# Sample attention with the probabilities held still, the branch factors moved to the outputs, and halves that alternate in the prompt attention

## The chip, the cores and the metric

The kernel runs on one core of one Trainium2 chip. The metric is the device time of one launch in microseconds (us). All arithmetic is fp32. TensorE (PE) multiplies, VectorE (DVE) does element-wise work and reductions, ScalarE (ACT) does functions and copies, GpSimd (POOL) does the convolution and some transfers, SyncE (SP) issues most transfers.

## The reference, cut to what matters

One decoder layer runs for a prompt of 256 tokens and for 8 samples of 8 tokens with a cache of 2048. The part that is changed is the attention (8 query heads, 2 key/value heads of width 64), which has three branches:

```
u = x @ w_in                                        # conv, q, k/v, gates, retention
k_cmp, v_cmp = mean over blocks of 64 cached rows   # branch 1
p_cmp = masked_softmax(q k_cmp - slope*dist);  o_cmp = p_cmp @ v_cmp
imp   = p_cmp summed over the 4 heads of a group    # picks 16 blocks of 64
p     = masked_softmax(q k_sel - slope*dist);  o_sel = p @ v_sel       # branch 2
p     = masked_softmax(q k_win - slope*dist);  o_win = p @ v_win       # branch 3
o     = g0*o_cmp + g1*o_sel + g2*o_win              # sigmoid gates, one per head and token
masked_softmax(s) = exp(s - max) / sum of exp       # over the allowed positions
```

Beside it stand a causal convolution of width 31 and a retention (two prompt chunks of 128 tokens, one of the 64 sample tokens). All three are multiplied by `w_out` and normed. A mixture of 32 experts (4 per token, up 1024x2048, down 1024x1024) follows.

## The kernel before

There is no scheduler: each engine has its program written out, and semaphores join them. PSUM has 8 banks; `jobs()` numbers every use of a bank, and job n waits until job n - 8 has been freed. `full(job)` waits until PE has filled a bank, `freed(job)` until a reader has emptied it.

The stages are: projection (23 weight tiles); row transposes; **sample attention** in four pairs of samples (`p` = 0 to 3); **prompt attention** in 8 steps (`n`, two query blocks `qi` of 128 tokens, 4 pairs of heads); retention and convolution; the output product; router; experts.

Sample attention, for pair `p`: PE writes scores (`sample_scores`, rows 0-63 of a bank for the first sample and 64-127 for the second), `add_bias` on DVE adds the distance tables and puts all 2688 columns into `S` (576 of the window, 2112 of the blocks, the sample's own rows last in each group). `compressed` makes the block probabilities, PE multiplies them with a constant (`sample_importance`), and `select` picks blocks, adds the mask to 2048 columns (L1457), takes the maximum (L1458) and releases the exponential on ACT (`exp_s`). `factor` on DVE makes gate / sum, and `scale_s` on ACT multiplies `S` with it. PE then transposes `S` in 22 blocks of 128 columns (`pt`), ACT and DVE copy them into `PT`, and `sample_output` multiplies: values stationary (128x128), 64 columns of `PT` moving, 22 products per sample, the second sample after the first.

Pages come from HBM by a table: SP reads page numbers in a register loop and issues 16 transfers a sample (L405), one window transfer a sample (L415). The pages for samples 4 to 7 may be issued only after `batch_means` = 8, that is after DVE's `cache_means(7)`, because they reuse that memory. `cache_means(6)` and `(7)` come behind `select(0)` on DVE.

Prompt attention, at step `n`: PE does the scores of the next two heads (`prompt_scores`: 64 rows of the array each, head group 0 with both its products, then head group 1), the outputs of the step before (`prompt_output`: group 0 writes PSUM rows 0-63, then group 1 rows 64-127), and the transposes. Retention has the same shape: two halves `z`, one after the other.

Of the kernel before, what the change touches and what calls it, by code (L numbers as in the profile page):

```python
# [117 lines left out]
def jobs():  # L118
# [5 lines left out]
    for p in range(4):  # L124
        out += [("pt", p, q) for q in range(6)]
# [5 lines left out]
    out += [("pcv",)] + [("pc", qi, g) for qi in range(2) for g in range(2)]  # L131
# [21 lines left out]
def build(nc, A, O):  # L153
# [11 lines left out]
    with ctx:  # L165
# [105 lines left out]
        S, Qbd, Vnew = su.take(2688), su.take(NB, 64), su.take(128)  # L271
# [68 lines left out]
        s_max, s_exp, s_fac, s_scaled = sem("s_max"), sem("s_exp"), sem("s_fac"), sem("s_scaled")  # L340
# [196 lines left out]
        def _(pe):  # L537
# [80 lines left out]
            def sample_output(p, b2):  # L618

                job, cols, b = ("o", p), half[b2], 2 * p + b2  # L620
                out = ps(job)[:, cols]
                mm(out, vcr[0:32, b2], PT[0:32, 21, cols], True, False)
                for t in range(21):
                    v = (win[:, b % 4, 1, t * 128:t * 128 + 128] if t < 4 else
                         Vnew if t == 4 else sel_slot[b][:, t - 5, 1])
                    last = mm(out, v, PT[:, t, cols], False, t == 20)
                return last

# [37 lines left out]
            def prompt_scores(qi, hh):  # L666
                i, g = hh % 4, hh // 4
                gp = slice(g * 64, g * 64 + 64)
                Kq = 128 * (qi + 1)
                job = ("ps", qi, hh)  # L670
                open_bank(pe, job)
                q = uT[gp, TQ + i, qi * 128:qi * 128 + 128]
                mm(ps(job)[:, 0:Kq], q, uT[gp, TSK, 0:Kq], True, True)
                close(mm(ps(job)[:, 256:256 + Kq], q, uT[gp, TWK, 0:Kq], True, True), job)

# [10 lines left out]
            prompt_scores(0, 4)  # L686
# [129 lines left out]
            for p in range(4):  # L816
                freed(pe, ("o", p))
# [1340 lines left out]
```

## Time and profile before

| what | value |
|---|---|
| times, 3 runs | 1485.47 us median, 1483.6 to 1494.07 |
| profiled execution | 1482.04 us, span 1480.4 us |
| PE busy | 1349.9 us (91%) |
| DVE, ACT, POOL busy | 523.0, 225.3, 247.7 us |
| moved by DMA | 488 MB |

Most of the span (from about 460 us) is the expert stage; the change touches the stretch from about 130 to 350 us. Busy shares over the whole span therefore say little here, and the views below are those of single stretches. Shapes are written as (partitions x elements); a stationary operand 128*64 has 128 rows and 64 columns. In this trace one fp32 product appears as two PE records, one fp32 transpose as one.

### The profile page before, as it was taken

The page shows a single profiled execution, that of the slowest core. Times are in us where ns is not written, and L with a number is a line of the kernel's source. Part 1 is how long each engine was busy: PE and PEld are TensorE (multiplying, and loading weights), DVE is VectorE, ACT ScalarE, POOL GpSimd, SP SyncE. Part 2 cuts the span into 40 slices and gives each one's busy share as a digit, 9 for nine tenths or more (in the row PEclk, how much of TensorE's full clock was granted, in tenths as well). Part 3 has the DMA queues.
Part 4 walks back from the last instruction along what each step waited for, and adds up shares of the span by engine and source line. Part 5 has one row for each costly group of instructions (what it writes and reads, how often), then busy time and mean ns, then how long its engine had stood idle before and what let it go on. Part 6 is the DMA issues. An engine that isn't in the chain of part 4 may idle for free.

```text
span 1480.4 us, 20460 instructions
## 1 busy us (share of the span) xinstructions
PE 1349.9 (91%) x6319; PEld 581.2 (39%) x6320; DVE 523.0 (35%) x985; ACT 225.3 (15%) x384; POOL 247.7 (17%) x384
## 2 busy tenths in 40 slices
PE   5996578778998899999999999999999999999972
PEld 3674467464443233333333333333333333333320
DVE  0147754757564122223232223222133222232333
ACT  0012322532111010111011111111011101111102
POOL 5405989840030000000000000000000000000000
PEclk9998788677989999999999999999999999999986
DMA  9995374253437999999999999999999999999971
GB/s 351 369 295 165 103 242 159 87 139 120 195 128 283 415 417 418 416 406 416 418 408 395 409 415 411 396 396 417 404 407 382 418 418 405 374 417 418 417 299 37
DMA packets 118869, 488.00 MB, mean 330 GB/s; under 512 B 17585, under 2 KB 42754, under 8 KB 84946
## 3 DMA queue, kind: packets, MB, share of 16 engines
q1 hardware_dynamic: 102674, 449.33, 76.8%
q0 software_dynamic: 10160, 23.91, 4.9%
q10 hardware_dynamic: 5984, 14.11, 2.7%
q8 instruction: 28, 0.46, 0.1%
q14 instruction: 23, 0.19, 0.0%
HBM read 494.20 MB, written 9.47 MB: 340 GB/s over the span
## 4 chain that ended last, share of the span: by engine, by line
PE 80%; DVE 7%; DMA 4%; SPq 3%; issue 3%; ACTq 1%; ACT 1%; DVEq 0%; POOL 0%; POOLq 0%
PE psum L539 74%; PE psum L542 6%; SPq L405 2%; DMA early<-in_w_down 2%; DMA arena<-in_w_in 1%; DMA arena<-in_w_up 1%; ACTq L1095 1%; DVE arena L1361 1%; DVE arena L1332 1%; SPq L472 0%; DVE arena L1510 0%; DVE arena L1506 0%; SPq L402 0%; DVE arena L1457 0%; DVE arena L1458 0%
## 5 line engine op out<-in xcount | busy, mean ns | idle before, releaser
L539 PE MATMUL psum<-arena 128*64 128x512 f32 (+11 forms) x2862 | 645.0, 527 | 44.8 <-DMA arena<-in_w_in 18.3
L539 PE MATMUL psum<-early,arena 128*64 128x512 f32 (+1 forms) x1928 | 456.7, 601 | 7.9 <-issue 6.8
L539 PEld LDWEIGHTS psum<-arena 128*64 128x64 f32 (+5 forms) x2862 | 273.6, 159 | 382.8 <-issue 323.6
L539 PEld LDWEIGHTS psum<-early,arena 128*64 128x64 f32 (+1 forms) x1928 | 148.7, 141 | 281.5 <-issue 276.9
L1916 DVE SCALAR_TENSOR_TENSOR arena<-psum,arena 128x1024 f32<-128x1024 f32 (+1 forms) x96 | 122.8, 1280 | 233.4 <-PE psum L539 233.4
L2043 POOL DMA_INDIRECT arena<-h_dram,arena x32 | 31.7, 992 | 908.1 <-PE psum L542 841.6
L542 PE MATMUL psum<-arena 128*128 128x128 f32 (+4 forms) x797 | 120.2, 299 | 41.2 <-ACT arena L1132 32.6
L1902 DVE COPY arena<-arena 128x3 f32 (+1 forms) x32 | 5.4, 169 | 419.1 <-ACT y_part L1260 419.1
L542 PEld LDWEIGHTS psum<-arena 128*128 128x128 f32 (+4 forms) x797 | 94.0, 150 | 106.2 <-issue 92.7
L539 PE MATMUL psum<-y_part 64*128 64x512 f32 (+1 forms) x444 | 122.0, 639 | 11.7 <-DVE arena L1916 5.4
L2005 POOL TENSOR_SCALAR arena<-arena,conv_w 128x256 f32<-128x256 f32 (+1 forms) x120 | 84.3, 703 | 11.8
L1255 ACT ACTIVATE arena<-psum 128x1024 f32<-128x1024 f32 x27 | 27.6, 1023 | 364.2 <-PE psum L539 364.2
L539 PEld LDWEIGHTS psum<-y_part 64*128 64x128 f32 (+1 forms) x444 | 31.5, 170 | 98.1 <-issue 98.1
L2006 POOL TENSOR_TENSOR arena<-arena 128x256 f32<-128x256 f32 (+1 forms) x120 | 67.4, 562 | 10.0
L1361 DVE TENSOR_REDUCE arena<-early 128x32 f32<-128x2048 f32 x16 | 35.8, 2279 | 93.7 <-DMA early<-in_pages 93.7
L1260 ACT ACTIVATE y_part<-psum 128x512 f32<-128x512 f32 x37 | 21.6, 597 | 237.0 <-PE psum L539 237.0
L1869 DVE TENSOR_TENSOR arena<-psum,arena 128x512 f32<-128x512 f32 x37 | 25.6, 691 | 70.5 <-issue 45.2
L1332 DVE COPY arena<-psum 128x128 f32<-128x128 f32 (+5 forms) x62 | 26.6, 441 | 31.3 <-PE psum L542 16.8
L1276 ACT ACTIVATE arena<-arena 128x512 f32<-128x512 f32 x27 | 17.0, 631 | 112.2 <-DVE arena L1876 112.2
L1230 ACT ACTIVATE arena<-psum 128x1024 f32<-128x1024 f32 x32 | 32.7, 1022 | 7.1 <-PE psum L542 7.1
L1252 ACT ACTIVATE arena<-psum 128x2048 f32<-128x2048 f32 x5 | 9.4, 1878 | 134.2 <-PE psum L539 134.2
L1880 DVE SCALAR_TENSOR_TENSOR arena<-arena 128x512 f32<-128x512 f32 (+1 forms) x32 | 24.8, 776 | 3.6
(219 smaller groups left out, 565.2 us busy)
## 6 DMA issues: line engine op xcount, KB each, us to landing
early<-in_w_up SPq DMA_DIRECT2D x128, 1024.0 KB, 14.1
arena<-in_w_up SPq DMA_DIRECT2D x128, 1024.0 KB, 12.8
arena<-in_w_down SPq DMA_DIRECT2D x64, 1024.0 KB, 12.6
early<-in_w_down SPq DMA_DIRECT2D x64, 1024.0 KB, 13.8
early<-in_pages SPq DMA_DIRECT2D x160, 128.0 KB, 3.0
arena<-in_w_in ACTq DMA_DIRECT2D x23, 512.0 KB, 7.0
arena<-in_pages POOLq DMA_DIRECT2D x32, 128.0 KB, 7.1
early<-in_pages POOLq DMA_DIRECT2D x32, 128.0 KB, 6.6
```

The costliest lines, as they stand in the source:

```text
L405: eng.dma_start(dst[:, bass.ds(k * 1024 + n * 256, 256)], A["pages"][bass.ds(page, 1), :, part * 256:part * 256 + 256].rearrange("a p n -> ...
L539: return TE.matmul(out, lhsT, rhs, start=start, stop=stop, skip_group_check=True)
L542: return TE.transpose(out, in_, ident[0:in_.shape[0], 0:in_.shape[0]])
L1230: SE.activation(x_sb.rearrange("p (a k) n -> p a (k n)", a=2), psum[:, 6:8, :], ACT.Copy).then_inc(x_ready, 1)
L1255: SE.activation(hidden[:, 0].rearrange("p (b n) -> p b n", b=2), psum[:, 0:2, :], ACT.Copy).then_inc(hu_ready, 1)
L1332: last = VE.tensor_copy(dst, src)
L1361: last = VE.tensor_reduce(cm[:, b, kind].rearrange("p (a b) -> p a b", b=2), cmp_slot[:, b % 2, :, kind].rearrange("p a (b s) -> p a b s", ...
L1869: VE.tensor_tensor(gg[:, :, cols], turned[:, :, 0:HALF], bias[:, 0].unsqueeze(2).to_broadcast([128, 8, HALF]), ADD)
L1916: return VE.scalar_tensor_tensor(out=a, in0=psum[0:M, at:at + 2, :], scalar=gate_now[0:M, m], in1=a, op0=MUL, op1=ADD)
L2005: seen(GE.tensor_scalar(tmp, src(t), conv_w[:, k, t:t + 1], None, MUL))
L2006: seen(GE.tensor_tensor(dst, dst, tmp, ADD))
L2043: pool.indirect_dma_start(out=xg, out_offset=None, in_=h_dram, in_offset=bass.IndirectOffsetOnAxis(ap=listed[:, i:i + 1] if i else slots[: ...
```

## The change

What it does:
- `sample_output` is turned: the 64 columns of `PT` of one sample are stationary, the values (128 columns) move. The two samples alternate. Results have queries in rows, so the three branches get 128 columns each of the bank of `("o", p)`: window at 0, chosen blocks at 128, compressed at 256. The sample's own rows `Vnew` become two tiles (window half, chosen half, the rest zero), so there are 23 products per sample instead of 22.
- `scale_s` is gone. `factor` stores into `fac_pair`, and `combine_output` on DVE applies it to the results (three instructions of 128x128 from PSUM); `turn_output` on PE transposes the sum into a new job `oT`, and `take_output` copies it as before.
- In `select` the mask addition and the maximum are one instruction with an accumulator, and the 64 own columns get a reduction of their own ahead of it.
- In `prompt_scores`, `prompt_output`, and retention (`att`, `ro`, `ri`) products of the two halves alternate.

```diff
-        out += [("pt", p, q) for q in range(6)]
+        out += [("pt", p, 0)] + ([("oT", p - 1)] if p else []) + [("pt", p, q) for q in range(1, 6)]
...
-            def sample_output(p, b2):
-                job, cols, b = ("o", p), half[b2], 2 * p + b2
-                out = ps(job)[:, cols]
-                mm(out, vcr[0:32, b2], PT[0:32, 21, cols], True, False)
-                for t in range(21):
...
-                    last = mm(out, v, PT[:, t, cols], False, t == 20)
+            def part_of_output(p, values, begin, end):
+                for n in range(begin, end):
+                    v, rows, t = values[n]
+                    for b2 in range(2):
+                        last = mm(ps(("o", p))[half[b2], 128:256], PT[rows, t, half[b2]], v(b2), n == 0, n == len(values) - 1)
...
+            def turn_output(p):
+                freed(pe, ("o", p))
+                open_bank(pe, ("oT", p))
+                close(turn(ps(("oT", p))[:, 0:128], o_rows), ("oT", p))
...
-                    pe.wait_ge(s_scaled, 2 * p + (1 if q == 0 else 2))
+                    pe.wait_ge(s_exp, 2 * p + (1 if q == 0 else 2))
...
+                    if p and q == 0:
+                        turn_output(p - 1)
...
-                sample_output(p, 0)
+                sample_output(p, window_values(p), 0)
+                sample_output(p, [(lambda b2: vcr[0:32, b2], slice(0, 32), 21)], 2)
+                chosen = chosen_values(p)
                 if p < 3:
+                    part_of_output(p, chosen, 0, 8)
                     sample_importance(p + 1)
-                close(sample_output(p, 1), ("o", p))
-                if p < 3:
+                    close(part_of_output(p, chosen, 8, 17), ("o", p))
                     sample_values(p + 1)
+                else:
+                    close(part_of_output(p, chosen, 0, 17), ("o", p))
+            turn_output(3)
...
+                for b2, t in enumerate((TSK, TWK)):
+                    for g in range(2):
+                        gp = slice(g * 64, g * 64 + 64)
+                        last = mm(ps(pair[g])[:, 256 * b2:256 * b2 + Kq], uT[gp, TQ + i, tokens], uT[gp, t, 0:Kq], True, True)
...
                 for g in range(2):
-                    m = 2 * n + g
-                    gp = slice(g * 64, g * 64 + 64)
                     freed(pe, ("ppt", qi, i + 4 * g))
...
+                for b2 in range(2):
+                    for k in range(qi + 1):
+                        for g in range(2):
+                            last = mm(out[g], kvR[:, k, 3 + 2 * b2, g * 64:g * 64 + 64], PTp[:, (2 * n + g) % 4, b2 * (qi + 1) + k], False,
                                       b2 == 1 and k == qi)
...
-                job = ("ri", z)
-                open_bank(pe, job)
-                for hh in (z, z + 2):
-                    for b in range(NB):
+                open_bank(pe, ("ri", z))
+            for hp in range(2):
+                for b in range(NB):
+                    for z in range(2):
+                        job, hh = ("ri", z), 2 * hp + z
...
-                scale_s(p, 0)
                 exp_s(p, 1)
-                scale_s(p, 1)
...
+            VE.memset(Vnew[64:128, 0], 0.0)
+            VE.memset(Vnew[0:64, 1], 0.0)
...
-                seen(VE.tensor_tensor(blocks, blocks, selb.unsqueeze(2).to_broadcast([128, 32, 64]), ADD))
-                seen(VE.tensor_reduce(mx[:, 2:3], S[:, 576:2688], AX, MAXOP))
-                VE.tensor_scalar(nmx[:, 2:3], mx[:, 2:3], -1.0, None, MUL).then_inc(s_max, 1)
+                seen(VE.tensor_reduce(mx[:, 2:3], S[:, 576:640], AX, MAXOP))
+                seen(VE.tensor_tensor_reduce(blocks, blocks, selb.unsqueeze(2).to_broadcast([128, 32, 64]), 1.0, mx[:, 2:3], ADD, MAXOP, mx[:, 3:4]))
+                VE.tensor_scalar(nmx[:, 2:3], mx[:, 3:4], -1.0, None, MUL).then_inc(s_max, 1)
...
+            def combine_output(p):
+                job = ("o", p)
+                full(dve, job)
+                seen(VE.tensor_scalar(o_rows, ps(job)[:, 0:128], fac_pair[:, p, 0:1], None, MUL))
+                seen(VE.scalar_tensor_tensor(out=o_rows, in0=ps(job)[:, 128:256], scalar=fac_pair[:, p, 1:2], in1=o_rows, op0=MUL, op1=ADD))
+                VE.tensor_tensor(o_rows, ps(job)[:, 256:384], o_rows, ADD).then_inc(bank_free[bank(job)], 1)
...
             for p in range(4):
-                factor(p, 1)
...
+                factor(p, 1)
                 if p < 3:
                     add_bias(p + 1)
                     compressed(p + 1)
                     select(p + 1)
...
+                combine_output(p)
+            take_output(3)
```

PE from the outputs of pair 2 to the first prompt job, before. Here 128x64 is a value product of the sample attention, the first 128x32 is `sample_importance(3)`, the L542 rows are transposes, the row 4x128 is `pcv`.

```order
L539 MATMUL psum<-arena 128x64 x6
L539 MATMUL psum<-arena,early 128x64 x16
L539 MATMUL psum<-arena 128x32
L539 MATMUL psum<-arena 128x64 x6
L539 MATMUL psum<-arena,early 128x64 x16
L542 MATMUL psum<-arena 32x128 x2
L542 MATMUL psum<-arena 128x128 x21
L542 MATMUL psum<-arena 32x128
L539 MATMUL psum<-arena 128x64 x44
L542 MATMUL psum<-arena 4x128
```

The same stretch of PE now:

```order
L540 MATMUL psum<-arena 64x128 x12
L540 MATMUL psum<-early,arena 64x128 x16
L540 MATMUL psum<-arena 128x32
L540 MATMUL psum<-early,arena 64x128 x16
L540 MATMUL psum<-arena 64x128 x2
L543 MATMUL psum<-arena 32x128 x2
L543 MATMUL psum<-arena 128x128 x22
L543 MATMUL psum<-arena 32x128
L540 MATMUL psum<-arena 64x128 x46
L543 MATMUL psum<-arena 128x128
L543 MATMUL psum<-arena 4x128
```

Ahead of `sample_importance(3)` stood 22 products and now 28; behind it 22 and now 18. The last pair has 46 products instead of 44, and one transpose stands between them and `pcv`.

DVE from the end of `select(3)` to the first work of the prompt, before (L1457 to L1459 are mask, maximum and its negation; L1492 the copies of an output; L1465 to L1467 the factor; L1332 the copies of transposes):

```order
L1457 TENSOR_TENSOR arena<-arena 128x2048
L1458 TENSOR_REDUCE arena<-arena 128x1
L1459 TENSOR_SCALAR arena<-arena 128x1
L1492 COPY arena<-psum 64x4x16 x2
L1465 TENSOR_SCALAR arena<-arena 128x1
L1466 RECIPROCAL arena<-arena 128x1
L1467 TENSOR_SCALAR arena<-arena 128x1
L1332 COPY arena<-psum 128x512 x2
L1332 COPY arena<-psum 128x128
L1332 COPY arena<-psum 32x128
L1492 COPY arena<-psum 64x4x16 x2
```

And now (L1484 to L1486 are maximum of the own columns, the fused instruction with its accumulator read, and the negation; L1499 to L1501 `combine_output`; L1509 the copies of an output; L1357 those of transposes; the last three rows ahead of the end are `combine_output(3)`):

```order
L1484 TENSOR_REDUCE arena<-arena 128x1
L1485 ISA arena<-arena 128x2048
L1485 ISA arena 128x1
L1486 TENSOR_SCALAR arena<-arena 128x1
...
L1357 COPY arena<-psum 32x128
L1492 TENSOR_SCALAR y_part<-arena 128x1
L1493 RECIPROCAL y_part<-y_part 128x1
L1494 TENSOR_SCALAR y_part<-y_part,arena 128x1
L1499 TENSOR_SCALAR arena<-psum,y_part 128x128
L1500 SCALAR_TENSOR_TENSOR arena<-psum,y_part,arena 128x128
L1501 TENSOR_TENSOR arena<-psum,arena 128x128
L1509 COPY arena<-psum 64x4x16 x2
```

The factor has moved behind the copies of the transposes, and three instructions from PSUM have come ahead of the output's copies.

## Rows read from the trace of the kernel before

**Rows 1.** Stretches: us; busy of PE, PEld, DVE, ACT, POOL; clock; DMA share; GB/s.

```profile
130.00:176.00 46.00, 26.72 (x173) 19.10 (x174) 38.52 (x82) 11.54 (x18) 41.63 (x49) 0.74 0.36 100
...
363.00:400.00 37.00, 37.00 (x120) 16.67 (x119) 15.41 (x32) 5.35 (x11) 0.00 (x0) 1.00 0.48 169
...
480.00:1400.00 920.00, 914.01 (x4280) 311.37 (x4276) 246.29 (x337) 105.74 (x125) 28.68 (x29) 1.00 1.01 408
```

**Rows 2.** The chain that ended last, sample attention: start us, us, what.

```profile
155.26 4.40 DVE arena L1361 x2
...
218.04 10.23 PE psum L539 x73
...
230.50 2.30 DVE arena L1457
232.82 2.37 DVE arena L1458
235.40 2.16 ACT arena L1126 x2
238.21 2.06 ACT arena L1132
240.41 3.60 PE psum L542 x18
...
244.72 10.42 PE psum L539 x88
```

**Rows 3.** Timeline: SP's last 32 pages, and DVE's copy of the importance in pair 3.

```profile
187.50 25.26 SPq L405 DMA_DIRECT2D arena<-in_pages  x32
...
228.30 0.19 DVE L1448 COPY arena<-psum 128x30 f32<-128x30 f32 x1 [2.31 <-PE psum L539]
```

**Rows 4.** Timeline of PE at full clock: records with 64 stationary columns.

```profile
161.50 1.36 PE L539 MATMUL psum<-arena 128*64 128x512 f32 x12
...
301.18 1.09 PE L539 MATMUL psum<-arena,y_part 128*64 128x128 f32 x8
...
391.30 7.09 PE L539 MATMUL psum<-arena 128*64 128x512 f32 x32
```

**Rows 5.** The chain: output product, 128 stationary and 512 moving columns.

```profile
362.80 27.70 PE psum L539 x64
```

**Rows 6.** Groups by line: busy us, mean ns of one, idle before.

```profile
L1417 DVE TENSOR_TENSOR arena<-psum,arena 128x128 f32<-128x128 f32 x4 | 1.1, 280 | 0.0
```

**Rows 7.** The chain through the prompt attention.

```profile
280.95 5.33 PE psum L539 x20
...
307.29 4.28 PE psum L539 x20
...
313.60 5.04 PE psum L539 x20
```

**Rows 8.** Stretches of the prompt attention and the retention, columns as in the first group.

```profile
281.00:287.30 6.30, 6.30 (x26) 3.84 (x26) 5.12 (x16) 3.79 (x15) 5.12 (x14) 0.50 0.01 1
...
294.00:300.00 6.00, 6.00 (x45) 4.41 (x45) 5.36 (x15) 2.97 (x9) 4.81 (x14) 0.95 0.01 3
...
338.00:344.00 6.00, 6.00 (x60) 5.80 (x59) 5.01 (x17) 0.41 (x2) 0.00 (x0) 0.50 0.01 3
```

**Rows 9.** The chain in the retention: `ri` on PE, then DVE's state.

```profile
338.27 6.65 PE psum L539 x64
...
348.02 0.75 DVE early L1635
```

**Rows 10.** Timeline of POOL's convolution and of PE's transposes of its result.

```profile
145.95 2.19 POOL L2006 TENSOR_TENSOR arena<-arena 128x256 f32<-128x256 f32 x1
...
149.25 0.72 POOL L2006 TENSOR_TENSOR arena<-arena 128x256 f32<-128x256 f32 x1
...
303.23 0.32 POOL L2006 TENSOR_TENSOR arena<-arena 128x64 f32<-128x64 f32 x1
...
321.35 0.44 PE L542 MATMUL psum<-arena 128*128 128x128 f32 x2
```

More of the change, by code:

```diff
@@ L130, in jobs @@
             out += [("imp", p + 1), ("vc", p + 1)]
-    out += [("pcv",)] + [("pc", qi, g) for qi in range(2) for g in range(2)]
+    out += [("oT", 3), ("pcv",)] + [("pc", qi, g) for qi in range(2) for g in range(2)]
     out += [("ps", 0, 0), ("ps", 0, 4)] + [("pct", qi, g) for qi in range(2) for g in range(2)]
@@ L270, in build @@
         su = Cut(U0 + 11 * NT, C0)
-        S, Qbd, Vnew = su.take(2688), su.take(NB, 64), su.take(128)
+        S, Qbd, Vnew, o_rows = su.take(2688), su.take(NB, 64), su.take(2, 128), su.take(128)
+        fac_pair = er.take(4, 2)
         ru = Cut(U0 + 11 * NT, C0)
@@ L745, in _ @@
                 for z in range(2):
-                    job = ("att", c, z)
-                    open_bank(pe, job)
-                    for hh in (z, z + 2):
-                        last = mm(ps(job)[0:M, hh * 128:hh * 128 + M], uT[head(hh), TRK + hh // 2, tok(c)],
-                                  uT[head(hh), TRQ + hh // 2, tok(c)], True, True)
-                    close(last, job)
+                    open_bank(pe, ("att", c, z))
+                for hh in range(RH):
+                    job = ("att", c, hh % 2)
+                    last = mm(ps(job)[0:M, hh * 128:hh * 128 + M], uT[head(hh), TRK + hh // 2, tok(c)],
+                              uT[head(hh), TRQ + hh // 2, tok(c)], True, True)
+                    if hh >= 2:
+                        close(last, job)
                 if c == 1:
@@ L758, in _ @@
                 for z in range(2):
-                    job = ("ro", c, z)
-                    open_bank(pe, job)
+                    open_bank(pe, ("ro", c, z))
                     freed(pe, ("att", c, z))
-                    for hh in (z, z + 2):
-                        out = ps(job)[0:M, hh * 64:hh * 64 + 64]
-                        last = mm(out, attT[0:M, hh, 0:M], rvR[0:M, c, hh * 64:hh * 64 + 64], True, c != 1)
-                        if c == 1:
-                            last = mm(out, q_dec[head(hh), hh // 2], S1[head(hh), hh // 2], False, True)
-                    close(last, job)
+                for hp in range(2):
+                    for z in range(2):
+                        hh = 2 * hp + z
+                        last = mm(ps(("ro", c, z))[0:M, hh * 64:hh * 64 + 64], attT[0:M, hh, 0:M], rvR[0:M, c, hh * 64:hh * 64 + 64], True, c != 1)
+                        if hp and c != 1:
+                            close(last, ("ro", c, z))
+                    if c == 1:
+                        for z in range(2):
+                            hh = 2 * hp + z
+                            last = mm(ps(("ro", c, z))[0:M, hh * 64:hh * 64 + 64], q_dec[head(hh), hh // 2], S1[head(hh), hh // 2], False, True)
+                            if hp:
+                                close(last, ("ro", c, z))
                 if c < 2:
@@ L785, in _ @@
             for z in range(2):
-                job = ("ri", z)
-                open_bank(pe, job)
-                for hh in (z, z + 2):
-                    for b in range(NB):
+                open_bank(pe, ("ri", z))
+            for hp in range(2):
+                for b in range(NB):
+                    for z in range(2):
+                        job, hh = ("ri", z), 2 * hp + z
                         last = mm(ps(job)[0:64, hh * 64:hh * 64 + 64], q_wide[head(hh), hh // 2, b],
                                   s_in[head(hh), hh // 2, b], b == 0, b == NB - 1)
-                close(last, job)
+                        if hp and b == NB - 1:
+                            close(last, job)
             for hp in range(2):
@@ L1477, in _ @@
                 if p:
-                    full(dve, ("o", p - 1))
+                    take_output(p - 1)
                 for q in (1, 3):
```

69 lines of the change are left out of this document (35 added, 34 removed).

## The prediction

> **What bounds the kernel now.** I read the stretches first. From 480 to 1400 us the DMA share is 1.01 and PE is busy 914 of 920 us: the experts' weights fill the queues, and nothing in that stage is touched. What the change earns must be earned before it; it then moves the whole stream forward, for the first weights are released by banks of the output product. From 130 to 176 us neither PE (26.7 of 46 us) nor DMA (0.36) is full: there the kernel is a chain of handovers [rows 1].
>
> Next the chain that ended last. It leaves pair 0 through DVE's means of the cache (L1361, ending at 159.7 us) and comes back to PE at 218.04 for the scores of pair 3 [rows 2]. Between them SP issues pages; the last 32 take it 25.26 us without a pause [rows 3], so its end moves with its start. What becomes faster inside pairs 1 and 2 is hidden by SP. Only two parts of the sample attention count: what stands ahead of `cache_means(7)`, and what follows 218.04.
>
> **The change, part by part.** The sum is made against the profiled execution, 1482.0 us, which lies 3.4 us under the median of the runs.
>
> *Ahead of the page stream.* Mask and maximum take 2.30 + 2.37 us in pair 3, and alike in pair 0 [rows 2]. The fused instruction is not in the trace. Its lower bound is one pass over the same 2048 columns, 2.3 us; its upper bound two, 4.7. I take one pass, since reducing (L1458) runs at the rate of adding (L1457), plus 0.35 us for the reduction of 64 columns and the accumulator read: gain 2.0 (bounds 2.3 and 0). Pair 0's factor leaves this place (0.5 us, three tiny steps), two clears of 64x128 come in (0.3 us). Gain 2.2 us, and the scores of pair 3 start at 215.8.
>
> *Value products of pair 3.* Before, 88 records took 10.42 us, 0.118 each [rows 2]. Now there are 92 with 64 stationary and 128 moving columns, and the samples alternate between the column halves. No row has this mix. With the same shape in one half only, 8 records take 1.09 us, 0.136 each. With 512 moving columns and alternating halves, 32 records take 7.09 us, 0.222 each [rows 4], where a record of the whole array takes 27.70/64 = 0.433 [rows 5]: alternation halves the cost. A third row has 12 records in 1.36 us; 4 are window scores of 512 columns (0.89 us together), so the 8 short ones cost 0.06 each [rows 4]. I take 0.065, near half of 0.136: 92 x 0.065 = 6.0 us, gain 4.4. Bounds: 0.060 (gain 4.9) and 0.136 (12.5 us, loss 2.1).
>
> Here the Trainium skill speaks against the change. "TensorE: Matmul & The Clock Gate", Part 3, The mechanism, says that a weight load overlaps products in flight only when the row group differs, and two column halves share all rows. By that rule every record would pay for its load as well, and the sum would be that of rival 1; by the row it is the one below. The trace does not agree with the rule: at 0.222 us a record, the alternating halves leave no room for a load.
>
> *From the scores of pair 3 to the choice of blocks.* The copy of the importance has waited 2.31 us for PE [rows 3], which is inside the first 22 products of pair 2. Now 28 stand ahead, each cheaper: 56 x 0.065 = 3.6 us against 44 x 0.118 = 5.2. Gain 1.6 us, all within that wait. At 0.136 a record it would be a loss of 2.4.
>
> *Mask, exponential, scaling of pair 3.* The same 2.0 us from the fused step. Then PE waits no longer for factor and scaling: the exponential ends at 237.56, the transposes began at 240.41. Gain 2.85 us [rows 2]. What is late next is the exponential itself; `combine_output(2)` lies beside it on DVE (three steps of 0.28 us [rows 6] against 2.16), so the transpose `oT` of pair 2 does not wait longer than the others.
>
> *The new tail of pair 3.* PE must wait for `combine_output(3)`: 3 x 0.28 us by L1417, which also reads 128x128 from PSUM [rows 6], 1.1 us with handovers, and then one transpose, 0.4 us with its start. Loss 1.5 us. `pcv` and all prompt work are queued on PE behind this wait; on ACT and DVE the first prompt steps wait for PE.
>
> Sum up to `pcv`: 2.2 + 4.4 + 1.6 + 2.0 + 2.85 - 1.5 = **11.5 us**. With the bad bounds (fused step 4.0 less, products 6.5 and 4.0 less) it is a loss of 3, with the good ones a gain of 13.
>
> *Prompt loop.* In the early steps PE is the late engine at half clock: 5.33 us for scores and outputs of a step [rows 7], with DVE busy 5.12 of 6.30 us [rows 8]. An output record there costs about 0.25 us (5.04/20 [rows 7]); 12 of them at half the price save 1.5 us, of which DVE, late next, gives back 0.5: gain 1.0 in each of three steps. The later steps are DVE's (busy 5.36 of 6.00 us, clock 0.95 [rows 8]): 0. The tail has two outputs of 20 records (4.28 and 5.04 us [rows 7]). Half their price is 2.2 and 2.5 us, but PE now waits for both heads' copies before the first product, 0.7 us each, and the first output then meets ACT's scaling of the last heads, where its gain mostly ends. Gain 2.0. Sum **5.0 us**, bounds 1 (half of the tail) and 6.5. The scores gain little: their two groups partly overlapped already.
>
> *Retention.* `ri` has 64 records in 6.65 us at half clock [rows 8, 9], one row half after the other. Alternating they should take 3.5. DVE is busy 5.01 of 6.00 us beside it [rows 8] and has four short steps of 0.3 to 0.75 us left up to the end of L1635, now at 348.8 [rows 9]: from 344.1, by when it is through with the norms, these end at 346.6. Gain 2.2 us. Lower bound 0, if weight loads set the pace. `att` and `ro` wait for DVE on both sides: 0. Sum **2.2 us**.
>
> *Cover.* PE transposes the convolution at 321.35; POOL ends it at 303.55. Of these 17.8 us I use 16.5 [rows 10]. POOL would be late next and caps the gain at 17.8 + 2.2 = 20.
>
> Total 11.5 + 5.0 + 2.2 = 18.7: 1463.3 us in a profiled execution and, 3.4 higher, **1467 us** as a median.
>
> **The rivals.**
> 1. *The halves don't overlap.* A record costs 0.136, as in one half alone. Value products 6.5 us worse, those ahead of the importance 4.0 worse, the prompt's outputs 4.5, `ri` 2.2: 1.5 gained, **1484**. For it: no row has this shape; against it, the rows of 512 columns and of the short scores [rows 4]. The Trainium skill's rule on weight loads, named above, leads to this case.
> 2. *The fused step takes two passes or more.* It then gives nothing in pairs 0 and 3: 18.7 - 4.0 = 14.7, **1471**. For it: the trace does not have the instruction. At three passes (7 us) 10 are left, 1475.
> 3. *The clock.* PE has less to do, so its granted clock may stay at the low one of its two levels (1.2 GHz) past 294 us, where it is 0.95 now [rows 8], and through the start of the value products. The later steps become PE's (1 us each for three), the products lose 1 to 3 us: 18.7 - 4 to 6, **1471 to 1473**. For it: it is at 0.50 in two of the three stretches of [rows 8].
> 4. *Slower.* The same low level goes on through the output product: its 64 records take 27.70 us at clock 1.00 [rows 1, 5], at 1.2 GHz they would take 55. 18.7 gained, 27.7 lost: **1495**. It decides once more than 19 us of work at the full clock falls to the low level. Against it: PE does not pause there, before or now.
> 5. *POOL's convolution ends later.* One of its products took 2.19 us instead of 0.72 beside L1457 [rows 10]; more of DVE's work with two operands now falls beside it. With 5 us of such delays the cap is 15: **1470**.
>
> **How the numbers follow.** Chances: my forecast (1461 to 1471) 0.55, rival 1 0.12, rivals 2 and 3 together 0.20, rival 4 0.05, rival 5 0.08. The range of 1459 to 1478 begins 0.4% under POOL's cap of 1465, the spread of runs, and leaves out rivals 1 and 4. About 1% (15 us) is what a measurement of this kernel can tell from no change. Faster by more, under 1470.6: the forecast but for its edge, a third of rivals 2 and 3, half of rival 5: 0.62. Slower by more: 0.07, rival 4 and bad ends of rival 1. The rest is 0.31.
>
> **What would show it.** In the profile after, the scores of pair 3 start near 215.8; the fused instruction takes 2.3 to 2.5 us; PE goes from the exponential to the transposes with no gap; the 92 records end within 6.5 us; PE waits 1.0 to 1.5 us ahead of the last `oT`; `pcv` stands near 243.5; PE waits under 1 us for the convolution; `ri` takes under 4 us; the expert stage is as long as before. The prediction is wrong if those records take over 0.1 us, if the fused step takes over 4, or if PE's lead at `pcv` does not reach the output product.

## The result and the profile after

| | before | after |
|---|---|---|
| median of 10 runs each | 1488.42 us (1478.66 to 1494.07) | 1468.15 us (1464.39 to 1469.53) |
| ratio after / before | | 0.9866, 95% interval [0.9839, 0.9894] |
| profiled execution: time, span | 1482.04, 1480.4 | 1469.43, 1467.7 |
| first products of the prompt (64 stationary, 4 moving columns) start | 255.19 | 248.80 |
| output product starts | 362.80 | 351.33 |
| last `w_down` arrives | 1425.2 | 1412.7 |

The kernel is 1.3% faster, and 1467 was forecast. But the two profiled executions lie only 12.6 us apart and the two medians 20.3, and the forecast for the profiled execution was 1463.3. So the number came out better than its steps; both differences are followed up below.

The chain that ended last through the sample attention, after (start us, us, what), against [rows 2]:

```profile
157.72 0.53 DVE arena L1389
...
212.55 4.16 DMA arena<-in_windows
216.85 10.72 PE psum L540 x86
229.10 0.36 DVE arena L1482
229.74 2.65 DVE arena L1485 x2
232.63 1.94 issue
234.90 4.09 PE psum L543 x18
239.70 7.52 PE psum L540 x92
247.32 0.36 DVE arena L1499
247.70 0.36 DVE arena L1500
248.43 0.44 PE psum L543 x2
248.87 2.76 PE psum L540 x32
```

Adding and taking the maximum (2.30 + 2.37 us before) are one row of 2.65. From the exponential the chain goes straight to the transposes (L543), and behind the 92 records of value products stands the new tail. The timeline has what the chain hides (SP, then PE, then DVE; in square brackets the idle time before and what ended it):

```profile
185.91 26.43 SPq L406 DMA_DIRECT2D arena<-in_pages  x32
...
216.85 8.47 PE L540 MATMUL psum<-arena 128*64 128x512 f32 x56 [6.49 <-DMA arena<-in_windows]
...
234.90 4.07 PE L543 MATMUL psum<-arena 128*128 128x128 f32 x18 [0.88 <-ACT arena L1158]
239.70 7.50 PE L540 MATMUL psum<-arena 128*64 128x128 f32 x92 [0.73 <-DVE arena L1357]
...
248.43 0.44 PE L543 MATMUL psum<-arena 128*128 128x128 f32 x2 [1.24 <-DVE arena L1501]
...
227.59 0.19 DVE L1475 COPY arena<-psum 128x30 f32<-128x30 f32 x1 [0.73 <-PE psum L540]
```

PE is through with pair 2 earlier and now stands idle for 6.49 us ahead of pair 3's scores, where before the transposes of pair 2 ended just ahead of them. (x56 counts records; a product is two.) The granted clock behind such pauses is in the third column from the right of these stretches (scores; transposes; value products; the experts' stage last, columns as in [rows 1]):

```profile
216.80:225.30 8.50, 8.45 (x58) 5.14 (x58) 4.99 (x12) 0.87 (x2) 7.49 (x12) 0.81 1.03 442
232.60:239.60 7.00, 4.49 (x19) 3.76 (x19) 3.19 (x10) 4.08 (x6) 6.27 (x9) 0.58 0.76 321
239.70:247.20 7.50, 7.50 (x92) 6.59 (x92) 0.42 (x3) 0.00 (x0) 6.77 (x9) 0.72 0.01 2
...
480.00:1400.00 920.00, 914.37 (x4285) 312.09 (x4281) 250.20 (x343) 106.41 (x125) 28.71 (x29) 1.00 1.01 410
```

The value products start at the low of the two levels (1.2 GHz) and rise to the high one (2.4 GHz) on the way: 0.72 on the mean. The experts' stage looks as before [rows 1].

Timeline of the retention (PE: transposes of the convolution, then `ri`) and of POOL beside the fused step of pair 0:

```profile
312.87 0.69 PE L543 MATMUL psum<-arena 128*128 128x128 f32 x2
...
328.95 3.57 PE L540 MATMUL psum<-early 64*64 64x64 f32 x61
...
146.29 2.72 POOL L2043 TENSOR_TENSOR arena<-arena 128x256 f32<-128x256 f32 x1
...
304.73 0.32 POOL L2043 TENSOR_TENSOR arena<-arena 128x64 f32<-128x64 f32 x1
```

`ri` took 6.65 us before [rows 9]. PE does not wait for the convolution, which ends at 305.05, 7.8 us ahead of its transposes.

### The profile page after: what moved, and what is told of

It is laid out like the page before. It is cut to its first block, busy times and chain, and to the rows that moved or that the text cites. A ratio compares the mean times of both kernels' runs of the same rounds, so it can differ in the third digit from the quotient of the medians.

```text
span 1467.7 us, 20530 instructions
## 1 busy us (share of the span) xinstructions
PE 1323.4 (90%) x6339; PEld 554.5 (38%) x6340; DVE 520.0 (35%) x1003; ACT 214.0 (15%) x376; POOL 248.9 (17%) x384
## 4 chain that ended last, share of the span: by engine, by line
PE 78%; DVE 8%; DMA 5%; SPq 4%; issue 3%; ACTq 1%; ACT 1%; DVEq 0%; POOL 0%; POOLq 0%
PE psum L540 72%; PE psum L543 5%; DMA early<-in_w_down 3%; SPq L406 2%; DMA arena<-in_w_in 1%; DVE arena L1357 1%; SPq L473 1%; ACTq L1127 1%; DVE arena L1547 1%; DVE arena L1386 1%; DVE arena L1543 1%; DVE arena L1485 0%; SPq L403 0%; DMA arena<-in_windows 0%; ACTq L1126 0%
## 5 line engine op out<-in xcount | busy, mean ns | idle before, releaser
L540 PE MATMUL psum<-arena 128*64 128x512 f32 (+9 forms) x2878 | 634.2, 532 | 66.5 <-DMA arena<-in_w_in 18.2
L540 PE MATMUL psum<-early,arena 128*64 128x512 f32 (+2 forms) x2056 | 462.5, 578 | 10.8 <-issue 6.6
L540 PEld LDWEIGHTS psum<-arena 128*64 128x64 f32 (+2 forms) x2878 | 263.6, 159 | 404.7 <-issue 351.7
L540 PEld LDWEIGHTS psum<-early,arena 128*64 128x64 f32 (+1 forms) x2056 | 154.3, 140 | 283.0 <-issue 272.7
L543 PE MATMUL psum<-arena 128*128 128x128 f32 (+5 forms) x801 | 123.3, 301 | 30.6 <-ACT arena L1158 9.2
L540 PE MATMUL psum<-y_part 64*128 64x512 f32 (+1 forms) x444 | 122.0, 639 | 11.7 <-DVE arena L1953 5.6
L543 PEld LDWEIGHTS psum<-arena 128*128 128x128 f32 (+5 forms) x801 | 94.7, 150 | 98.7 <-issue 76.8
L1357 DVE COPY arena<-psum 128x128 f32<-128x128 f32 (+5 forms) x62 | 26.1, 434 | 22.4 <-PE psum L540 11.3
```

Of the source, the lines that this page charges most:

```text
L540: return TE.matmul(out, lhsT, rhs, start=start, stop=stop, skip_group_check=True)
L543: return TE.transpose(out, in_, ident[0:in_.shape[0], 0:in_.shape[0]])
L1357: last = VE.tensor_copy(dst, src)
```

## Experiments

Marks quoted below are start times of the same instructions in each profiled execution. Ratios are against runs of the kernel before that were timed beside the experiment.

**1. Sample attention alone** (`sample_only`, an edit of the changed kernel): the prompt and the retention as before, each half for itself. An excerpt of the diff:

```diff
-                for b2, t in enumerate((TSK, TWK)):
-                    for g in range(2):
...
+                mm(ps(job)[:, 0:Kq], q, uT[gp, TSK, 0:Kq], True, True)
+                close(mm(ps(job)[:, 256:256 + Kq], q, uT[gp, TWK, 0:Kq], True, True), job)
...
```

> The sample attention as changed (values moving, factors on the outputs, fused mask and maximum); prompt and retention in the order of before. If the gains of the parts add up (my theory), pcv comes at 248.6 us as in the changed kernel and the span is 5 to 6 us longer than its 1467.7: the prompt loses its 2 and the retention its 3.5. Rival: the prompt's gain comes from the clock and the waits that the sample part leaves, not from alternation; then the span is that of the changed kernel within 1.5 us.

Measured: 1473.76 us median of 6 (1469.91 to 1476.53), 0.9913 [0.9874, 0.9952]. The prompt's first products start at 245.21, 10.0 us earlier than before. The value products of pair 3 here ran at the full clock:

```profile
215.07 9.07 PE L540 MATMUL psum<-arena 128*64 128x512 f32 x56 [4.35 <-DMA arena<-in_windows]
...
238.07 5.54 PE L540 MATMUL psum<-arena 128*64 128x128 f32 x92 [0.75 <-DVE arena L1349]
```

0.060 us a record: the good bound of the forecast. The same instructions in the full change took 7.50, so what differs there is the clock.

The expected marks did not come. The prompt starts 3.4 us earlier than expected, and the span is only 3.1 us longer than after's (1470.8 against 1467.7), not 5 to 6. The output product starts at 351.96, only 0.7 behind after; but ahead of the first expert product PE waits 10.12 us, where after waits 3.78, as every other profiled kernel with the new sample attention does:

```profile
454.33 9.12 PE L540 MATMUL psum<-early,arena 128*64 128x512 f32 x32 [10.12 <-issue]
```

So the 5.6 us between the two medians hold more than the alternation, if the timed runs had that wait too. What alternation does in the prompt is seen in a stretch of its later steps, `sample_only` first, then after (their prompts start 3.6 us apart, so the steps in it are not quite the same):

```profile
280.00:295.00 15.00, 15.00 (x74) 10.69 (x72) 11.20 (x31) 7.02 (x23) 12.18 (x32) 0.63 0.01 2
```

```profile
280.00:295.00 15.00, 12.70 (x84) 8.65 (x84) 13.61 (x41) 9.20 (x29) 12.11 (x32) 0.61 0.01 2
```

PE is busy 12.70 instead of 15.00 of 15 us, and DVE, at 13.61 instead of 11.20, is now the fuller engine there.

**2. Alternating halves in prompt and retention alone** (`halves_only`, an edit of the kernel before): the sample attention as before. An excerpt of the diff:

```diff
-                mm(ps(job)[:, 0:Kq], q, uT[gp, TSK, 0:Kq], True, True)
...
+                for b2, t in enumerate((TSK, TWK)):
+                    for g in range(2):
...
```

> Only the alternation in prompt and retention; the sample attention is that of before. If the parts add up, pcv stays at 255.0, the transposes of the convolution come 2 us earlier than 321.35 and the output product 5.5 us earlier than 362.80: span 1475. Rival: alternation gains nothing there because DVE bounds those steps: the output product at 361 to 363, span 1479 to 1481.

Measured: 1485.08 us median of 10 (1475.01 to 1488.18), 0.9966 [0.9935, 0.9997]. From the convolution's transposes to the output product it takes 38.6 us instead of 41.45, so the retention's part stands alone. But this execution showed something that the first profile of before did not have:

```profile
247.47 19.58 PE L539 MATMUL psum<-arena 32*128 32x64 f32 x88 [0.73 <-DVE arena L1340]
```

The unchanged value products of pair 3 took 19.58 us instead of 10.42 [rows 2], so neither expectation can be read off against the first profile: the output product starts at 367.51 and the span is 1485.6. Against `before_third` (experiment 9), whose value products ran at the same low clock, the output product comes 3.8 us earlier (5.5 expected) and the end 3.8.

**3. Mask and maximum apart** (`unfused`): the change with the two old instructions.

```diff
-                seen(VE.tensor_tensor_reduce(blocks, blocks, selb.unsqueeze(2).to_broadcast([128, 32, 64]), 1.0, mx[:, 2:3], ADD, MAXOP, mx[:, 3:4]))
...
+                seen(VE.tensor_tensor(blocks, blocks, selb.unsqueeze(2).to_broadcast([128, 32, 64]), ADD))
+                seen(VE.tensor_reduce(mx[:, 2:3], S[:, 576:2688], AX, MAXOP))
...
```

> The changed kernel with mask and maximum as two instructions again. If the fused step's 2.0 us count once ahead of the pages and once in pair 3, pcv comes 4.0 us later (252.6) and the span is 1471.7. Rival: the lead at the page stream is lost to SP's own pace, so that only pair 3's counts: pcv at 250.6 to 251.

Measured: 1474.04 us, one execution, 4.6 over the profiled after. Here are DVE's rows of pair 3, first apart, then fused:

```profile
233.09 2.45 DVE L1484 TENSOR_TENSOR arena<-arena 128x2048 f32<-128x2048 f32 x1
235.57 2.35 DVE L1485 TENSOR_REDUCE arena<-arena 128x1 f32<-128x2112 f32 x1
```

```profile
229.48 0.22 DVE L1484 TENSOR_REDUCE arena<-arena 128x1 f32<-128x64 f32 x1
229.74 2.63 DVE L1485 CUSTOM_DVE_ANT_1 arena<-arena 128x2048 f32<-128x2048 f32 x1
232.30 0.08 DVE L1485 DVE_READ_ACCUMULATOR2_ANT arena<- 128x1 f32 x1
```

4.83 us from start to end against 2.90: one pass, and a gain of 1.9 where 2.0 was forecast. In pair 0, from the start of the step to the end of the means, it is 14.09 us apart and 12.16 fused, again 1.9. The scores of pair 3 started at 219.68, 2.8 later than with the fused step; 0.6 of it comes from a pair 0 that started later in this execution. The first products of the prompt start at 252.39, 3.6 later (4.0 expected), though the value products took 5.54 us here instead of 7.50. So the step counts twice, in pair 0 through the page stream and in pair 3, as far as one execution can tell.

**4 and 5. Samples in turn** (`sample_in_turn`, and `in_turn_timed`, the same kernel timed): 64 stationary columns, but one sample after the other.

```diff
-                for n, (v, rows, t) in enumerate(values):
-                    for b2 in range(2):
+                for b2 in range(2):
+                    for n, (v, rows, t) in enumerate(values):
```

> The changed kernel, but the value products of the first sample all stand before those of the second, in each part. If alternation of the column halves is what makes a record cheap, the 92 records of pair 3 take 92 x 0.136 = 12.5 us or more (7.5 now), the importance of pair 3 comes 2 to 4 us later, and pcv at 255 to 258. Rival: the shape alone (64 stationary columns) makes them cheap; then they stay at 7.5 to 8.5 us and pcv at 249.

> The same kernel as the one in which the samples' value products don't alternate, now timed. Theory: a record costs 0.104 us in place of 0.060 at full clock, so that the median is 4 us above that of the changed kernel, 1472; its single run at 1467.7 had luck with the clock. Rival: products in turn keep PE busy, so that the clock stays at its full level and the loss is made up: 1467 to 1469.

Measured: 1467.67 us in a single execution, then 1471.48 as median of 4 (1470.42 to 1473.24), 0.988 [0.9826, 0.9934], against 0.9866 for the change. The rows of the single one, and the stretch that holds them, at a granted clock of 1.00:

```profile
236.65 2.16 PE L543 MATMUL psum<-arena 128*128 128x128 f32 x18 [0.97 <-ACT arena L1158]
239.60 9.54 PE L540 MATMUL psum<-arena 128*64 128x128 f32 x92 [0.80 <-DVE arena L1357]
...
236.00:250.00 14.00, 11.70 (x110) 10.89 (x110) 3.26 (x10) 2.44 (x6) 12.63 (x16) 1.00 0.41 171
```

The 92 records lie between what was expected (12.5) and what the rival had (7.5 to 8.5). At the same clock a record costs 0.104 in turn and 0.060 alternating, where the old form cost 0.118. So, given the turned form, the alternation carries 4.0 of 4.9 us, and the turned operands alone 0.9. Part of the 4.0 can be given back. In this execution PE kept its clock in turn (transposes 2.16 us instead of 4.07), and the whole was no slower than after's executions; in the profiled one of the four timed runs (1473.24) the transposes took 3.58 and the value products again 9.54. The prompt's first products start at 250.74 and 252.65 in turn, at 248.80 and 247.62 alternating. By the medians alternation is worth 3.3 us, by the ratios 2.1, and the intervals overlap: the size of its part in the time is indicated, not shown.

**6 and 7. Work in PE's waits** (`before_warm`, `warm_pair3`). The kernel before with six products of 128x512, whose result nothing uses, in the wait ahead of pair 3's transposes; and the changed kernel with six such products ahead of pair 3's scores and three ahead of its transposes.

```diff
...
+                    if p == 3 and q == 1:
+                        idle_products(job, 6)
```

```diff
...
+                    if p == 3 and q == 0:
+                        open_bank(pe, ("oT", 2))
+                        idle_products(("oT", 2), 3)
...
+                if p == 2:
+                    open_bank(pe, ("sw", 3, 0))
+                    idle_products(("sw", 3, 0), 6)
```

> The kernel before, with six products of 128x128 by 128x512 whose results nobody reads, put on PE into the wait ahead of pair 3's transposes. Theory: the times of the kernel before spread from 1476 to 1494 because the 88 value products of pair 3 find the clock at either level (10.4 us in its own profile, 19.6 in the run with only the halves changed). With PE busy in the wait they take 10.4 us always, the transposes 2.3 instead of 3.6 to 4.1, and the median falls by 5 to 8 us to about 1482. Rival: the spread comes from elsewhere (SP's pace, the experts' stream); then the median stays at 1487 to 1489.

> The changed kernel with such products in two waits of PE: six ahead of the scores of pair 3, three ahead of the transpose of pair 2's output. Theory: the scores of pair 3 take 5 us less than 9, the transposes 2.3 instead of 4.1 and the 92 value products 5.5 instead of 7.5: pcv 3 to 5 us earlier, median 1463 to 1465. Rival: the products put in delay the scores or the transpose, or the clock is not what costs there: 1467 to 1470.

Measured: `before_warm` 1486.2 us median of 10 (1476.14 to 1491.74), 0.9969 [0.9934, 1.0004]; `warm_pair3` 1468.37 of 4 (1468.1 to 1471.15), 0.9868 [0.9813, 0.9922]. The expected medians, about 1482 and 1463 to 1465, did not come. Of the ten runs of `before_warm` four took 1476 to 1482 us and six 1485 to 1492, so the spread stayed, though in its profiled run the value products took 10.42 us. In `warm_pair3` the transposes and the value products took what was expected, and the scores less than in after, though more than expected:

```profile
215.46 7.47 PE L540 MATMUL psum<-arena 128*64 128x512 f32 x56 [1.68 <-DMA arena<-in_windows]
...
232.44 2.16 PE L543 MATMUL psum<-arena 128*128 128x128 f32 x18 [0.97 <-ACT arena L1169]
235.40 5.54 PE L540 MATMUL psum<-arena 128*64 128x128 f32 x92 [0.80 <-DVE arena L1368]
```

The prompt started at 242.55, 6.2 us ahead of after, and the output product at 344.90, 6.4 ahead. The added products can have made 4.8 of the 6.2: the scores of pair 3 already came 1.4 earlier, 0.9 of it from pair 0, where both kernels are alike. The span is only 1.2 shorter. Of the 6.4, 5.5 are left at the first expert product, 4.0 where the last expert's products could begin. The timelines show where most of the rest went; `warm_pair3`, then after:

```profile
1387.07 9.72 PE L540 MATMUL psum<-early,arena 128*64 128x512 f32 x32 [3.69 <-issue]
```

```profile
1387.28 1.94 PE L540 MATMUL psum<-early,arena 128*64 128x512 f32 x8
1391.09 5.37 PE L540 MATMUL psum<-early,arena 128*64 128x512 f32 x24 [1.88 <-issue]
```

```profile
1383.00:1397.00 14.00, 10.31 (x38) 3.33 (x38) 4.06 (x8) 0.64 (x2) 0.00 (x0) 0.76 1.01 416
```

```profile
1383.00:1397.00 14.00, 12.12 (x60) 4.80 (x56) 4.05 (x8) 1.23 (x2) 0.00 (x0) 1.00 1.01 419
```

With the DMA queues full (1.01), both kernels wait there. The warm one is 4.0 us ahead, waits 3.69 ahead of all 32 products, and runs them at a clock of 0.76 (`warm_pair3` is the first stretch, after the second); after has eight of them behind it, waits 1.88, and runs the rest at 1.00. Both end these 32 records within 0.4 us of each other, at 1396 to 1397. What ended the wait is named only "issue"; that it was the arrival of weights is my reading of the full queues, not shown.

**8 to 10. The same kernels again** (`before_again`, `before_third`, `after_again`): no edit, one more execution each of before, before and after.

> The kernel before, unchanged, profiled a second time. Its runs so far fall into two groups, 1476 to 1483 and 1489 to 1494 us, and its profiled execution (1482.0) is of the first. If the groups differ in how pair 3's value products were clocked, an execution of the second group shows them at about 19.6 us instead of 10.42, as halves_only showed them, everything after them 9 us later, and the same times everywhere else. The rival, that the groups part elsewhere, shows value products of about 10.4 us at 1489 or more, and the 9 us between two other marks. An execution of the first group would repeat the marks of the profile within 1 us.

> The kernel before, unchanged, a third execution, so that one of each group is likely: the same expectations as for the second. What is compared are the starts of pair 3's scores (216.75), of the convolution's transposes (321.35), of the output product (362.8), of the expert products (458.17) and the end.

> The changed kernel, unchanged, profiled a second time: if its low clock between 216 and 247 us follows from the same waits each time, pair 3's scores again take 8.3 to 8.6 us and its value products 7.3 to 7.7, and the output product starts within 1 us of 351.3. If the clock there is chance, one of these differs by over 2 us, and the end moves with it by up to 5.

Measured: 1478.31, 1491.02 and 1467.53 us. The two executions of before, both on one chip, agree up to the value products of pair 3, which they start 1.0 us apart (timeline of each, then the stretch from 246 us of each with its clock, 0.99 and 0.50):

```profile
246.26 10.43 PE L539 MATMUL psum<-arena 32*128 32x64 f32 x88 [0.73 <-DVE arena L1332]
```

```profile
247.26 19.57 PE L539 MATMUL psum<-arena 32*128 32x64 f32 x88 [0.73 <-DVE arena L1332]
```

```profile
246.00:260.00 14.00, 13.49 (x129) 12.95 (x129) 2.35 (x21) 0.27 (x1) 12.64 (x16) 0.99 0.21 69
```

```profile
246.00:260.00 14.00, 13.27 (x60) 12.47 (x59) 0.53 (x3) 0.60 (x1) 12.63 (x16) 0.50 0.00 1
```

9.1 of the 12.7 us between them arise in this one group of records, 2.2 in the prompt; the output products start 12.5 us apart and the ends 12.7. Of 29 timed runs of before that stood beside experiments 1 to 10, 7 took 1476 to 1483 us and 22 took 1485 to 1494. Those runs have no trace, but each has its mean granted clock. With the 7 runs beside experiment 11 they part by it: the 11 runs up to 1485.04 us have 0.937 to 0.944, the 25 slower ones 0.928 to 0.936. That it is this group of records each time is shown for one execution of before and one of `halves_only`, and the times fill the range between 1483 and 1489 too, so two clean groups they are not. `after_again` repeats after:

```profile
216.24 8.22 PE L540 MATMUL psum<-arena 128*64 128x512 f32 x56 [6.92 <-DMA arena<-in_windows]
...
238.47 7.55 PE L540 MATMUL psum<-arena 128*64 128x128 f32 x92 [0.73 <-DVE arena L1357]
```

Its output product starts at 349.74, 1.5 earlier, where I had written within 1 us, and the scores are 0.1 us under the expected 8.3; the value products are as expected.

**11. Work in two waits of before** (`before_warm_two`): six idle products ahead of the transposes of pair 2 as well as of pair 3.

```diff
-                    if p == 3 and q == 1:
+                    if p >= 2 and q == 1:
```

(The diff is against `before_warm`.)

> The kernel before, with six more products (128 stationary, 512 moving columns, result not used) in each of two waits of PE, ahead of the transposes of pair 2 and of pair 3. before_third took 19.57 us for pair 3's value products at the low clock and ended at 1491.0, before_again 10.43 and 1478.3. If PE's pauses of 6 us in pairs 2 and 3 decide together which clock the value products get, the runs lose their second group: all within 1474 to 1482, a median near 1477, ratio to before 0.991. The rival, that it is decided elsewhere (what PE did before pair 2, or after pair 3), keeps both groups, and the median stays at 1485 to 1489 as before_warm had it (1486.2).

Measured: 1480.82 us median of 4 (1479.75 to 1482.67), 0.9966 [0.9927, 1.0006], beside 7 runs of before from 1478.46 to 1492.15. None of the four runs is slow, and their mean clocks are all 0.941 to 0.944; four are few, since 2 of the 7 runs of before beside them were under 1483 too. In the profiled one (1480.99) the value products took 10.42 us. The median is 3.8 us over what I expected, and the trace has a place for that: the output product starts at 360.26, 2.5 ahead of before, but PE then waits 9.16 us ahead of the first expert product, instead of 3.36 to 3.39 in the three executions of before, the same place as in `sample_only`:

```profile
461.93 9.63 PE L539 MATMUL psum<-early,arena 128*64 128x512 f32 x32 [9.16 <-issue]
```

What PE waits for there is not shown. With one pause filled (`before_warm`) the slow runs had stayed. That the pauses of PE in pairs 2 and 3 together decide at which clock these products run is so indicated, not settled, and why one execution of before falls on one side and the next on the other stays open.

## Why the prediction was right, and where its steps were not

The time (1467 against 1468.15) and the side were right, but that was in part luck: two errors cancelled. The sum of 18.7 us was 6.1 too large for the profiled execution (1463.3 against 1469.43), and the median, put 3.4 over it, lies 1.3 under it. A gain of 12.6 us in the profiled execution is what rival 3, the clock, had (12.7 to 14.7). Step by step, with profiled executions against each other:

- *Ahead of the page stream, forecast 2.2.* **Right where it arises, but it did not reach pair 3 in this pair of executions.** From the start of pair 0's step to the end of the means it is 12.1 and 12.2 us in the two executions of after and 14.6 to 14.8 in all three of before. But the step itself started 1.0 later in the profiled after (146.08 against 145.12; 145.12 to 146.62 in the executions of before), so the means end only 1.6 us earlier, at 158.24. SP's last 32 pages then take 26.43 us instead of 25.26 [rows 3]; `before_again` has 26.29, so that is spread and not the change. Last, DVE gets the first bank at 220.14 instead of 219.25: -0.9. Idle for 6.49 us before, PE runs the scores at a mean clock of 0.81, 0.50 up to 220 us. In experiment 7, with work in that wait, the first bank came 2.37 us after the start of the scores instead of 3.29, and the 56 records took 7.47 instead of 8.47 us.
- *"Inside pairs 1 and 2 is hidden by SP".* True of the profiled execution of before, and only just. In `before_again` and `before_third` PE does not wait ahead of pair 3's scores, and the chain that ended last comes to them through pair 2's mask, exponential, scaling and transposes. There the scores start at 218.90 and 219.13, and what the change takes out of pair 2 counts too; the two executions of after have them at 216.85 and 216.24.
- *Ahead of the importance, 1.6.* Right: the copy comes at 227.59 instead of 228.30, a lead of 0.7 out of -0.9.
- *Fused step, 2.0.* Right: the exponential starts at 232.60 instead of 235.40, which adds 2.1. Experiment 3 shows one pass. Rival 2 falls.
- *No wait for factor and scaling, 2.85.* Right: the transposes start at 234.90 instead of 240.41, which adds 2.7. "No gap" was 0.88 us of handover. They then take 4.07 us at clock 0.58 instead of 3.60 [rows 2]: -0.5, not in the sum. Two other executions of before have 4.07 too, so that is not the change alone.
- *Value products, 4.4.* Mis-sized: 10.42 to 7.50 is 2.9. The record price of 0.065 was right for the full clock (0.060 in experiments 1, 3 and 7); the mean clock of 0.72 made it 0.082. The 0.136 of the bad bound, read from eight records [rows 4], was too high: 92 in turn took 0.104. This is the start of rival 3, which had a price of 1 to 3 us and took 2.0.
- *New tail, -1.5.* Right: 1.24 us wait and the transpose.
- Up to the prompt 6.4 instead of **11.5**. The missing 5.1 are 3.1 + 0.5 + 1.5. Of the 3.1, 0.6 were missing at the end of the means and 1.2 went with SP's pages, both within the spread of executions; 1.3 and the 2.0 behind it arise on PE, mostly by its clock. With the waits filled the prompt started 12.6 us ahead of before, 1.4 of which the filling doesn't explain.
- *Prompt loop, 5.0.* **The mis-sized term.** From the first products to the convolution's transposes it is 66.2, 60.7 and 62.9 us in three executions of before, 64.1 and 63.9 in two of after. Over all profiled executions it is 60.7 to 66.2 (six without alternation there, mean 64.0) and 61.7 to 64.1 (seven with it, mean 63.2): 0.7 us on the mean, and nothing near 5. Alternation did take the work off PE (busy 54.8 us of this stretch before, 46.6 after), but DVE has 46.8 us of its own in it and is busy 13.61 of the 15 us shown in experiment 1. The sum let DVE give back 0.5 us a step; by these figures it gave back nearly all. The ratios of `sample_only` and the change (0.9913 and 0.9866) would give some 7 us for all alternation outside the sample attention, that of `halves_only` 5, both with wide intervals, the first with the wait of 10.12 us in it.
- *Retention, 2.2.* Slightly more: `ri` 3.68 us, and the stretch from the convolution's transposes to the output product is 38.4 us (38.2 in `after_again`) against 41.45 in all three of before. No other term is as steady, and with it the lead at the output product is 11.5 us.
- *Convolution, the cap.* It did not bind. Its product beside the fused step took 2.72 us, as 2.19 before beside L1457 [rows 10], but the others take 0.72 and it ends 1.5 later in all. Rival 5 did not come.
- *Output product.* 28.60 us instead of 27.70 [rows 5], clock 0.97 over its stretch (28.79 in `after_again`). Rival 4 saw the right place, and its reason against was wrong: PE does pause there now, 3.20 us ahead of the last transposes (0.21 before). The product took 0.9 us longer and not 27.
- *Rival 1* falls by the 0.060 a record. The Trainium skill ("TensorE: Matmul & The Clock Gate", Part 3, The mechanism) says that weight loads overlap products in flight only in another row group. The trace does not agree: in turn, where the transposes and the products of one half use the same rows, PE was busy 11.70 and its weight loads 10.89 of 14 us (experiment 4), so loads ran beside products there too; the measurement decides. The 0.104 in turn is near a quarter of 0.433 [rows 5], as 128 moving columns are a quarter of 512, and alternating gives 0.060. That the two halves' products then run beside each other is my reading.
- *Expert stage, "as long as before".* 964.4 instead of 967.0 us from its first product to the last arrival. It is no rigid block: the lead of 11.5 at the output product is 9.8 at the first expert product, 12.5 at the last arrival, and 12.7 at the end. Experiment 7 shows the other side, 6.4 us of lead that shrinks to 1.2. "It then moves the whole stream forward" was too simple.
- *The median.* I put it 3.4 over the profiled execution. For after it is 1.3 below (1469.43 and 1468.15), for before 6.4 above, since the profiled execution belonged to the quicker quarter. Against the quick executions of before (1482.04 and 1478.31 against 1469.43 and 1467.53) the change brings about 11.7 us. The rest of the 20.3 is that most runs of before are slower than these; one such execution paid 9 us for the value products of pair 3, and for the others the lower mean clock speaks. The ten runs of after lie within 1464 to 1470.

What stays open: what decides the clock of a single execution of before, what the alternation in the prompt is worth beyond the 0.7 us of the marks, and what PE waits for ahead of the first expert product and at 1383 us.

## What to carry to other kernels

Where a stage is a chain of short handovers, a change that makes PE's share shorter also makes its pauses longer, and part of the gain can go back as a lower clock in the next group of records: price the new pauses with rows at both levels of the clock. Products with 64 stationary columns gain by alternating column halves, here 0.104 to 0.060 us a record. Where a second engine is nearly as full, as DVE was in the prompt, cheaper products on PE bring little: add up that engine's busy time over the stretch first. Before you measure a gain near 1%, profile the kernel before more than once: one place whose clock differs between executions can be as large as the change.

## What the runs showed of the hardware

- One and the same group of 88 records (nearly all 128 rows by 128 stationary columns, 64 moving) took 10.43 us at a granted clock of 0.99 and 19.57 at 0.50, in two executions of one program, with the same pause of 0.73 us in front.
- The fused instruction (128x2048 fp32, addition and maximum) took 2.35 us in pair 0 and 2.63 in pair 3 (2.35 in `after_again`), and 0.08 for reading the accumulator. Apart they took 2.45 and 2.35.
- POOL's product of 128x256 took 2.72 us beside the fused instruction and 0.72 alone.
- Six idle products in a wait of PE shortened the 18 transposes behind it from 3.60 us (4.07 in two other executions) to 2.19, and did nothing measurable for the time of the kernel (0.9969 [0.9934, 1.0004]).
